# A feed-forward stage in which one plain F32 product replaces three products of rounded F32R parts

## The edit

The weights of the feed-forward part are no longer split: TensorE reads the raw units as F32, and a raw place is now free once TensorE has used it. The norm ahead (`n3`) writes the tokens once, as F32, into `h_f`, the even chunks by ScalarE and the odd ones by VectorE. The gated values are kept once as F32 (`hid_f`). Every product is one F32 matmul: 256 columns for `w1` and `w3`, 512 for `w2`. A group of both halves fits one PSUM bank, and four banks take turns in place of two pairs. ScalarE no longer copies the low part out, and VectorE multiplies by the root straight from PSUM.

```diff
-    whole_units = [n for n in range(NS) if n not in {unit_at[f"mod{l}", c, half] ...}]
+    whole_units = [n for n in range(NS) if n not in {unit_at[f"mod{l}", c, half] ...} and n not in ff_at.values()]
...
+        h_f = bias_b[:, 0:CH, :]
...
 # ScalarE
-            split(at["ff"] + 2)
-            late_norm("n3", None)
+            late_norm_even("n3")
             row_squares("n3", lambda t: xs[:, t, :], late_x("n3", 1), 0)
...
             for j in range(HF):
-                split(ff_at[1, j] + 3)
-                copy_low(g0 + 2 * j)
-                act.wait_ge(sem("ff_rooted"), 2 * j + 1)
+                act.wait_ge(emptied["dve"], emptied_by(group_at["ff"] + 2 * j)[1])
                 nc.scalar.activation(hid_s[:, j % 2, :], hid_s[:, j % 2, :], ACT.Silu).then_inc(sem("ff_silu"), 1)
-                ...
-                nc.scalar.activation(hid_hi[:, j % 2, :], hid_f[:, j % 2, :], ACT.Copy).then_inc(sem("ff_hid_hi"), 1)
...
 # VectorE
+            def rooted(dst, g):
+                dve.wait_ge(product, g + 1)
+                ins = nc.vector.tensor_tensor(by_tokens(dst), by_tokens(bank[g % 4][:]), root_twice, ALU.mult)
                 ins.then_inc(emptied["dve"], 1)
...
             split(at["qkv1"] + 2)      # unchanged, ahead of the residual sum
...
 # TensorE, w2 units
-                pe.wait_ge(lo_ready, splits_before(m + 1))
-                pe.wait_ge(sem("ff_hid_lo"), j + 1)
-                hi, lo = unit_view(w_hi, m, 2), unit_view(w_lo, m, 2)
+                pe.wait_ge(*raw_landed(m))
+                pe.wait_ge(sem("ff_hid"), j + 1)
+                w = raw_unit(m).rearrange("p (a n) -> p a n", a=2)
...
-                            ins = three(bank[4 + 2 * t + half][:], hid_hi[:, j % 2, tok], hid_lo[:, j % 2, tok], hi[:, c, n], lo[:, c, n], ...)
+                            ins = nc.tensor.matmul(bank[4 + 2 * t + half][:], hid_f[:, j % 2, tok], w[:, c, n], ...)
 # TensorE, w1 and w3 units
-                    who, n = emptied_by(g - 2 if j else g0 - 1)
+                    who, n = emptied_by(g - 4)
...
-                            nc.tensor.matmul(b[:], hi[:, c, f], h_both[:, :, c, 0:TOK], start=c == 0, stop=False)
-                            ins = nc.tensor.matmul(b[:, 0:TOK], lo[:, c, f], h_hi[:, c, 0:TOK], start=False, stop=c == CH - 1)
+                        for i in range(2):
+                            ins = nc.tensor.matmul(b[:, i * TOK:(i + 1) * TOK], w[:, c, i * P:(i + 1) * P], h_f[:, c, 0:TOK],
+                                                   start=c == 0 and i == 0, stop=c == CH - 1 and i == 1)
```

More of the change, by code:

```diff
@@ L192, in build @@
     single = 0
-    whole_units = [n for n in range(NS) if n not in {unit_at[f"mod{l}", c, half] for l, blocks in MODS for c in blocks for half in range(2)}]
+    whole_units = [n for n in range(NS) if n not in {unit_at[f"mod{l}", c, half] for l, blocks in MODS for c in blocks for half in range(2)} and n not in ff_at.values()]
     def splits_before(n):
@@ L412, in build @@
         hid_f = sb("hid_f", [P, 2, 512], F32, lay_2)
-        hid_hi = sb("hid_hi", [P, 2, 512], F32R, lay_2)
-        hid_lo = sb("hid_lo", [P, 2, 512], F32R, lay_2)
+        sb("hidden_below_stick_end", [P, 4, 512], F32, lay_2)
         lay_2.close()
@@ L654, in build @@
         signals["h_full"] = {"n0": CH // 2, "n1": CH // 2}
+        for role in ("h_hi", "h_lo"):
+            signals[role]["n3"] = CH // 2
         for role in ("root_spread", "root_kept"):
@@ L734, in late_turned, with late_done @@
             return bank[(4, 6, 5, 7)[c % 4]][:, 0:TOK]
[L736 to L743, removed]
+        def late_done(st, c):
+            if st != "n3":
+                return (reached(st, "h_lo", c + 1),)
+            by_act, by_dve = c // 2 + 1, (c + 1) // 2
+            return (reached(st, "h_hi", by_act),) + ((reached(st, "h_lo", by_dve),) if by_dve else ())
         def late_root(st):
@@ L984, in late_norm, with late_norm_even @@
                     nc.scalar.activation(h_hi[:, c, 0:TOK], late_turned(c), ACT.Copy, scale=late_gain(st, c)).then_inc(stage_sem["h_hi"], 1)
+            def late_norm_even(st):
+                for c in range(0, CH, 2):
+                    act.wait_ge(*reached(st, "transposed", c + 1))
+                    nc.scalar.activation(h_f[:, c, 0:TOK], late_turned(c), ACT.Copy, scale=late_gain(st, c)).then_inc(stage_sem["h_hi"], 1)
             def row_squares(st, src, x_done, sums):
@@ L1214, in _ @@
             split(at["o0"] + 4)
-            split(at["ff"] + 2)
-            late_norm("n3", None)
+            late_norm_even("n3")
             row_squares("n3", lambda t: xs[:, t, :], late_x("n3", 1), 0)
[L1218 to L1226, removed]
             for j in range(HF):
-                split(ff_at[1, j] + 3)
-                copy_low(g0 + 2 * j)
-                act.wait_ge(sem("ff_rooted"), 2 * j + 1)
+                act.wait_ge(emptied["dve"], emptied_by(group_at["ff"] + 2 * j)[1])
                 nc.scalar.activation(hid_s[:, j % 2, :], hid_s[:, j % 2, :], ACT.Silu).then_inc(sem("ff_silu"), 1)
[L1233 to L1237, removed]
-                nc.scalar.activation(hid_hi[:, j % 2, :], hid_f[:, j % 2, :], ACT.Copy).then_inc(sem("ff_hid_hi"), 1)
-                split(ff_at[1, min(j + 1, HF - 1)] + 2)
             split(at["qkv1"] + 2)
@@ L1415, in late_norm, with late_norm_odd @@
                                                    ALU.mult, ALU.subtract).then_inc(stage_sem["h_lo"], 1)
+            def late_norm_odd(st):
+                for c in range(1, CH, 2):
+                    dve.wait_ge(*reached(st, "transposed", c + 1))
+                    nc.vector.tensor_scalar(h_f[:, c, 0:TOK], late_turned(c), late_gain(st, c), None, ALU.mult)\
+                      .then_inc(stage_sem["h_lo"], 1)
             def late_diag(st):
@@ L1808, in _ @@
             residual("o0", "o0", 2, None)
-            late_norm("n3")
+            late_norm_odd("n3")
             roots("n3", TT)
@@ L1824, in _ @@
             for j in range(HF):
-                split(ff_at[1, j] + 3)
                 if j == 0:
                     keep_root("n3")
-                dve.wait_ge(product, g0 + 2 * j + 1)
                 if j >= 2:
                     dve.wait_ge(sem("ff_hid"), j - 1)
[L1831 to L1835, removed]
-                if j >= 2:
[L1837 to L1842, removed]
+                rooted(hid_s[:, j % 2, :], g0 + 2 * j)
+                if j >= 2:
+                    wait_used(dve, ff_at[2, j - 2])
+                rooted(hid_f[:, j % 2, :], g0 + 2 * j + 1)
                 dve.wait_ge(sem("ff_silu"), j + 1)
                 nc.vector.tensor_tensor(hid_f[:, j % 2, :], hid_s[:, j % 2, :], hid_f[:, j % 2, :], ALU.mult).then_inc(sem("ff_hid"), 1)
[L1845 to L1851, removed]
             split(at["qkv1"] + 2)
@@ L2191, in late_norm @@
                     if c >= 4:
-                        pe.wait_ge(*reached(st, "h_lo", c - 3))
+                        for done in late_done(st, c - 4):
+                            pe.wait_ge(*done)
                     for t in range(TT):
@@ L2199, in spread_root @@
                 pe.wait_ge(*reached(st, "diag", TT))
-                pe.wait_ge(*reached(st, "h_lo", CH))
+                for done in late_done(st, CH - 1):
+                    pe.wait_ge(*done)
                 for t in range(TT):
@@ L2593, in ff_out @@
                 m = ff_at[2, j]
-                pe.wait_ge(lo_ready, splits_before(m + 1))
-                pe.wait_ge(sem("ff_hid_lo"), j + 1)
-                hi, lo = unit_view(w_hi, m, 2), unit_view(w_lo, m, 2)
+                pe.wait_ge(*raw_landed(m))
+                pe.wait_ge(sem("ff_hid"), j + 1)
+                w = raw_unit(m).rearrange("p (a n) -> p a n", a=2)
                 for half in range(2):
+                    n = slice(half * 512, (half + 1) * 512)
                     for t in range(TT):
@@ L2600, in ff_out @@
                             tok = slice(c * TOK + t * P, c * TOK + (t + 1) * P)
-                            n = slice(half * 512, (half + 1) * 512)
-                            ins = three(bank[4 + 2 * t + half][:], hid_hi[:, j % 2, tok], hid_lo[:, j % 2, tok], hi[:, c, n], lo[:, c, n],
-                                        j == 0 and c == 0, j == HF - 1 and c == 1)
+                            ins = nc.tensor.matmul(bank[4 + 2 * t + half][:], hid_f[:, j % 2, tok], w[:, c, n],
+                                                   start=j == 0 and c == 0, stop=j == HF - 1 and c == 1)
                         if j == HF - 1 and (t, half) != (1, 1):
@@ L2611, in _ @@
                     g = g0 + 2 * j + (kind == 3)
-                    pe.wait_ge(lo_ready, splits_before(m + 1))
-                    who, n = emptied_by(g - 2 if j else g0 - 1)
+                    pe.wait_ge(*raw_landed(m))
+                    who, n = emptied_by(g - 4)
                     pe.wait_ge(emptied[who], n)
[L2615 to L2621, removed]
```

(10 more changed lines are left out.)

## The computation

```python
D_FF = 2816

def swiglu(h, w1, w3, w2):
    hid = jax.nn.silu(jnp.einsum('bsd,df->bsf', h, w1)) * jnp.einsum('bsd,df->bsf', h, w3)
    return jnp.einsum('bsf,fd->bsd', hid, w2)

# second_block, layer 0
hn = rmsnorm(h, ffn_norm[i])
h = h + swiglu(hn, w1[j], w3[j], w2[j])
```

## Where the time went without the edit

| what | value |
|---|---|
| median of the runs | 1796.93 us |
| span of the profiled execution | 1794.0 us |
| TensorE busy over the span | 1706.6 us (95%) |
| VectorE / ScalarE busy | 701.4 us (39%) / 522.5 us (29%) |
| from 668 to 820 us: TensorE busy, granted clock | 151.51 of 152.00 us, 1.00 |
| from 668 to 820 us: VectorE / ScalarE busy | 102.04 / 74.07 us |
| from 668 to 820 us: DMA share, rate | 0.56, 187 GB/s |
| from 1000 to 1800 us: DMA share, rate | 0.98, 408 GB/s |
| a raw unit of 1024 KB from issue to landing | 5.2 us |

### Profiler output for the unedited kernel

The page is one execution under the profiler, slowest core; times in us unless marked ns, Lnnn a source line. Parts: engine busy times, 40 slices in busy tenths (PEclk is TensorE's granted clock), DMA queues, the critical chain, the costliest instruction groups (busy, mean ns, idle before and its releaser), DMA issues.

```text
span 1794.0 us, 38835 instructions
## 1 busy us (share of the span) xinstructions
PE 1706.6 (95%) x17029; PEld 1071.1 (60%) x17029; DVE 701.4 (39%) x1207; ACT 522.5 (29%) x916; POOL 56.2 (3%) x54
## 2 busy tenths in 40 slices
PE   6999999999989999999999999999999999998876
PEld 3776677896668778888876344434535353442313
DVE  3673864335776766666675111011011111110011
ACT  3435844334565655445453000000000000000001
POOL 0120000010200000000000000000000000000000
PEclk9999999999999999999998999999999999999999
DMA  9453035554424745555559999999999999999995
GB/s 340 141 209 120 2 119 204 142 159 95 83 72 162 192 141 188 188 192 189 180 195 396 425 408 399 423 424 425 423 426 423 425 423 425 425 423 426 423 426 226
DMA packets 152399, 498.13 MB, mean 278 GB/s; under 512 B 27624, under 2 KB 54672, under 8 KB 121520
## 3 DMA queue, kind: packets, MB, share of 16 engines
q1 hardware_dynamic: 150272, 491.85, 71.7%
q0 software_dynamic: 912, 3.31, 0.6%
q10 hardware_dynamic: 1056, 0.57, 0.1%
HBM read 494.62 MB, written 1.07 MB: 276 GB/s over the span
## 4 chain that ended last, share of the span: by engine, by line
issue 48%; PE 40%; DVE 6%; ACT 4%; POOL 1%; DMA 0%; ACTq 0%; POOLq 0%; DVEq 0%
PE bank L2124 8%; PE bank L2126 8%; PE bank L2125 8%; PE bank L2622 3%; PE bank L2319 2%; PE bank L2623 2%; DVE w_lo L1329 1%; ACT w_hi L914 1%; PE bank L2368 1%; PE bank L2354 1%; PE bank L2148 1%; PE bank L2182 1%; PE bank L2251 1%; PE bank L2400 1%; PE bank L2469 1%
## 5 line engine op out<-in xcount | busy, mean ns | idle before, releaser
L1329 DVE TENSOR_TENSOR w_lo<-raw,w_hi 128x2048 fp32r<-128x2048 f32 x97 | 221.0, 2289 | 168.3 <-ACT w_hi L914 168.3
L914 ACT ACTIVATE w_hi<-raw 128x2048 fp32r<-128x2048 f32 x98 | 185.8, 1908 | 128.8 <-PE bank L2126 86.1
L1989 DVE TENSOR_TENSOR act_s<-act_s,bank 128x384 f32<-128x384 f32 (+1 forms) x40 | 22.7, 617 | 419.9 <-PE bank L2736 419.9
L2124 PE MATMUL bank<-h_both,w_hi 128*128 128x256 f32 (+1 forms) x480 | 153.2, 319 | 2.9 <-DVE w_lo L1329 2.8
L2736 PE MATMUL bank<-ring_top,xe 128*32 128x512 f32 (+1 forms) x1440 | 144.7, 546 | 5.9 <-DMA ring_top<-in_e_w 5.4
L2125 PE MATMUL bank<-h_both,w_hi 128*128 128x256 f32 (+1 forms) x480 | 150.3, 313 | 0.0
L2126 PE MATMUL bank<-h_both,w_lo 128*128 128x256 f32 (+1 forms) x480 | 150.2, 313 | 0.0
L2736 PE MATMUL bank<-ring_h,xe 128*32 128x512 f32 (+1 forms) x1280 | 125.8, 540 | 4.7 <-DMA ring_h<-in_e_w 4.7
L1277 ACT ACTIVATE act_s<-bank 128x384 f32<-128x384 f32 (+1 forms) x40 | 19.1, 543 | 367.6 <-PE bank L2736 367.6
L2622 PE MATMUL bank<-h_both,w_hi 128*128 128x512 f32 x352 | 123.3, 394 | 1.0 <-DVE w_lo L1329 1.0
L2124 PE MATMUL bank<-w_hi,h_both 128*128 128x512 f32 x288 | 115.1, 400 | 0.4 <-DVE h_both L1456 0.4
(11 more groups left out here) (352 smaller groups left out, 2482.2 us busy)
## 6 DMA issues: line engine op xcount, KB each, us to landing
ring_w<-in_e_w SPq DMA_DIRECT2D x72, 1024.0 KB, 25.4
ring_top<-in_e_w SPq DMA_DIRECT2D x56, 1024.0 KB, 23.9
ring_h<-in_e_w SPq DMA_DIRECT2D x40, 1024.0 KB, 22.9
raw<-in_w SPq DMA_DIRECT2D x33, 1024.0 KB, 5.2
ring_low<-in_e_w SPq DMA_DIRECT2D x32, 1024.0 KB, 21.8
raw<-in_w_qkv SPq DMA_DIRECT2D x24, 1024.0 KB, 5.1
ring_top<-in_e_w SPq DMA_DIRECT2D x32, 768.0 KB, 24.1
ring_h<-in_e_w SPq DMA_DIRECT2D x32, 768.0 KB, 23.0
```

The costliest lines, as they stand in the source:

```text
L914: nc.scalar.activation(w_hi[:, split_slot(m), :], raw_unit(m), ACT.Copy).then_inc(hi_ready, 1)
L1329: nc.vector.tensor_tensor(w_lo[:, split_slot(m), :], raw_unit(m), w_hi[:, split_slot(m), :].bitcast(F32), ALU.subtract).then_inc(lo_ready, 1)
L1989: ins = nc.vector.tensor_tensor(act_s[:, t, 0:width], act_s[:, t, 0:width], bank[3 + t][:, 0:width], ALU.mult)
L2124: nc.tensor.matmul(out_, a_hi, b_hi, start=start, stop=False)
```

## On the chip

Run time went up by 2.4%.

The changed kernel takes 1840.95 us (median of 4 runs, 1838.22 to 1842.39) against 1796.38 us before (median of 4 runs): 44.6 us more, a ratio of 1.0245 with a 95% interval of 1.0231 to 1.0260. The profiled execution has a span of 1840.0 us against 1794.0 us.

The account below looks back on a forecast made before the run. TensorE was taken to bound the feed-forward part: 41 us more for its products, perhaps 1 us saved at the start, some 2.5 us lost at the end, about +42 us in sum. Forecast 1839 us, range 1831 to 1848.

Parts of the forecast that it names:

- The stage is bound by TensorE, and the work taken off VectorE and ScalarE brings nothing: Feed-forward part, 668 to 820 us: TensorE busy 151.51 of 152.00 us; removed splits and copies lie on engines not the limit.
- An F32 product costs 0.855 us at 512 columns and half of that at 256: Feed-forward products: 352 x 0.428 + 88 x 0.855 = 226 us against 185 us before, 41 us more.
- The start of the stage saves about 1 us: Start of the feed-forward part: perhaps 1 us of norm and split saved.
- The end of the stage loses 2.5 us: End of feed-forward: second qkv1 unit loads late, its splits end some 2.5 us after the last product, residual sum waits.
- The experts, bound by DMA, only shift: Experts behind the feed-forward part: bound by DMA, they start later by the same amount as the residual sum.
- The strongest rival: Feed-forward products: both records at F32R pace, one column a cycle; stage about 123 us, kernel 1735 us; faster by over 0.2%: 0.04.

## Looking back

### Why the prediction was right in direction and size, and where it was short

The main cause: TensorE sets the time of the feed-forward part, and one plain F32 product takes it longer than the three F32R matmuls it replaces. A product of 512 columns takes 0.859 us against 3 x 0.233 = 0.70 us, a chunk of 256 columns 0.432 against 0.35 us. With 88 and 352 of them that is 14 and 29 us, 43 us by the paces; the stage grew from 186.4 to 228.1 us, by 41.7 of the 44.6 us that the kernel lost. With the `w2` products alone put back to three F32R matmuls, splits included, the stage had 215.3 us and the kernel 1824.35 us, 16.6 us less, of which 3.4 us is a shorter way out of the stage; with half of all F32 products left out and all transfers kept, the stage had 116.1 us.

- *The stage is bound by TensorE, and the work taken off VectorE and ScalarE brings nothing.* Right but for 1.0 us: for so long TensorE had waited for splits in the stage before, and these waits are gone. VectorE and ScalarE lost 98 and 81 us of work over the kernel; TensorE is busy 192.00 of 192.00 us from 668 to 860 us, and with half of the products left out the stage fell from 228.1 to 116.1 us.
- *An F32 product costs 0.855 us at 512 columns and half of that at 256.* Right: 0.859 and 0.432 us. The price was there before the change, in two products of 512 columns on the gate rows that stood as four records and held TensorE for 1.71 us. The Trainium skill, "FP8 and Floating Point Precision", section "TensorE Precision Notes", says that a true FP32 product takes four passes through the array. This trace agrees: four passes of 512 columns at 2.4 GHz, a column a clock, are 0.853 us, and 0.859 was measured.
- *The start of the stage saves about 1 us.* Right: from the first transpose to the first product it is 2.12 us (650.07 to 652.19) against 3.07 us before (649.10 to 652.17). It does not show in the total, as in the profiled execution the products ahead, which the change leaves as they were, ended 1.0 us later; why they did, no run shows.
- *The end of the stage loses 2.5 us.* Mis-sized, though the mechanism was as told. VectorE's split of the second `qkv1` unit ended 2.5 us after the last product, and the residual sum behind it waited. But before the change that sum had started 0.5 us ahead of the end of the last product, so it came 3.0 us later, not 2.5. And the prediction counted no drop of the clock: the idle stretch of 3.71 us was followed by a granted clock of 0.50 from 884 to 890 us. The 16 transposes behind it took 3.73 us (883.99 to 887.72) where the same 16 at the start of the stage took 2.12 at 1.00, and the first eleven `qkv1` matmuls started over 2.28 us (887.72 to 890.00) where they had taken 1.27 before (842.55 to 843.82). The way from the last product to the first `qkv1` matmul thus grew by 3.4 us, from 4.0 to 7.4, and with the 1.0 us of the eleven matmuls this term is 4.4 us instead of 2.5. With only VectorE's order turned, so that the residual sum came ahead of the second split, the way was 2.9 us, the clock stayed at 1.00 and the kernel took 1836.85 us, 4.1 us less; four of its five runs lie below every run of the changed kernel.
- *The experts, bound by DMA, only shift.* Right that they shift: from the first `qkv1` matmul to the end of the span it is 951.5 us before and 952.3 us after, and 949.7 us with VectorE's order turned, 951.7 with the `w2` products put back and 953.1 with half of the products left out. That DMA bounds them is argued from its share of 0.98 before; no run tested it.

The sum by the traces is 41.7 for the stage, 3.4 for the way behind it and 0.8 from the first `qkv1` matmul on, 45.9 us, with the first product at 652.2 us in both; the spans differ by 46.0 us and the medians by 44.6. The forecast of about 42 us was short by what the end cost beyond 2.5 us and by the 1.0 us of the start that the total does not show.

The strongest rival, that the two records of an F32 product would each go at the F32R pace and the kernel fall to 1735 us, failed: a record took 0.429 us at 512 columns where an F32R matmul took 0.233.

### What to carry to other kernels

Count what a change of number format does to the engine that is busy, in its own paces from the trace, before counting what it frees on the others: here three rounded matmuls were cheaper than one plain one, 0.70 against 0.86 us. A format's price can sometimes be read from a small use of it that is already in the kernel; look at the start of what follows, not at the durations of the records. When a buffer's release moves from an early step (the split) to a late one (the product), look at the last units of the stage: whoever needs the next load there waits, and work that needs no load can be put ahead of it.

### What the runs showed of the hardware that was not expected

- One idle stretch of TensorE of 3.71 us was followed by some 6 us at half the clock; after 7.21 us of idle time, in the kernel with half of the products left out, the first transposes and `qkv1` matmuls went at half the clock as well (eleven matmuls over 2.28 us again). Before the change, with idle pieces of 0.71, 0.54 and 0.17 us at this place, and with VectorE's order turned, with 0.34 us, the clock stayed at 1.00. The length of one idle piece does not settle it: in the same trace of the changed kernel the clock was at 0.50 from 525 to 531 us, where TensorE had idle pieces of 0.81 and 2.04 us with eight transposes between them, and at 1.00 from 553 to 555 us in spite of a piece of 1.38 us. What settles it was not tested. The Trainium skill, "TensorE: Matmul & The Clock Gate", section "What's actually happening", says that the throttled clock is the default and that activity releases it, which these rows agree with.
- At half the clock the F32R matmuls of 256 columns followed each other at 0.213 us (nine steps from 888.08 to 890.00), which is 256 columns at 1.2 GHz, a column a clock. At the upper level they took 0.120 us before the change, 12% above 256 columns at 2.4 GHz (0.107 us), and those of 512 columns 0.233 us in the feed-forward part and 0.227 us from 370 to 373 us, 9% and 6% above 512 columns (0.213 us). A plain F32 product of 512 columns (0.859 us) was within 1% of four such passes. So three F32R matmuls cost 3.3 of those passes, and the distance to a plain product is smaller than three to four. The cause of the 6 to 12% stays open.
